# The sixth late conditioning chunk multiplied in the attention stage, the third expert's weights asked for in its old place

**Profile.** How to read it: one execution, slowest core, us unless ns; L and a number is a source line. 1 busy time by engine, 2 the same in 40 slices (tenths; PEclk the granted TensorE clock), 3 DMA queues, 4 the chain that set the end, 5 groups by cost and what they waited for, 6 DMA issues and landing times.

```text
span 762.7 us, 9761 instructions
## 1 busy us (share of the span) xinstructions
PE 730.6 (96%) x3883; PEld 485.9 (64%) x3883; DVE 354.0 (46%) x798; ACT 188.0 (25%) x412; POOL 58.8 (8%) x69
## 2 busy tenths in 40 slices
PE   6999999998889999999989999999999999999996
PEld 4677778786524434343334886788888888885442
DVE  2125666785721212121121876364276656567445
ACT  5014323533511111111011338131321111111002
POOL 3033660040000000000001000000000000000000
PEclk9999999999999999999999999999999999999999
DMA  9998956956999999999999963123454645443401
GB/s 339 339 339 249 396 192 222 354 205 261 351 377 415 416 414 416 418 413 415 419 409 368 371 227 111 46 66 111 151 181 135 197 146 185 157 175 111 165 28 58
DMA packets 78250, 197.27 MB, mean 259 GB/s; under 512 B 3343, under 2 KB 38520, under 8 KB 72312
## 3 DMA queue, kind: packets, MB, share of 16 engines
q1 hardware_dynamic: 77248, 195.37, 68.6%
q10 hardware_dynamic: 664, 0.80, 0.4%
q0 software_dynamic: 288, 0.41, 0.3%
HBM read 195.33 MB, written 1.05 MB: 257 GB/s over the span
## 4 chain that ended last, share of the span: by engine, by line
PE 75%; SPq 10%; DMA 7%; DVE 5%; ACT 1%; issue 1%; POOL 1%; DVEq 0%; ACTq 0%
PE ps L1502 18%; PE ps L1218 9%; PE ps L777 9%; PE ps L1563 9%; PE ps L1294 5%; PE ps L903 4%; PE ps L1127 4%; SPq L572 4%; PE ps L914 2%; DMA arena<-in_w_up 2%; DMA ring<-in_w_ada 2%; SPq L578 2%; PE ps L1089 2%; PE ps L1099 2%; DMA ring<-in_w_in 2%; PE ps L1303 2%
## 5 line engine op out<-in xcount | busy, mean ns | idle before, releaser
L1218 PE MATMUL ps<-ring,arena 128*64 128x512 f32 x352 | 77.6, 593 | 3.1 <-DMA ring<-in_w_up 2.5
L903 PE MATMUL ps<-hs,ring 128*128 128x256 f32 (+1 forms) x288 | 66.2, 384 | 1.0 <-DMA ring<-in_w_in 1.0
L903 PEld LDWEIGHTS ps<-hs,ring 128*128 128x128 f32 (+1 forms) x288 | 52.7, 187 | 12.7 <-issue 3.8
L1218 PEld LDWEIGHTS ps<-ring,arena 128*64 128x64 f32 x352 | 26.3, 137 | 52.5 <-issue 52.5
L2848 DVE SCALAR_TENSOR_TENSOR arena<-arena,own_rows,ps 128x256 f32<-128x256 f32 x16 | 7.7, 480 | 106.8 <-ACT arena L1884 106.8
L777 PE MATMUL ps<-hs,ring 128*128 128x256 f32 x240 | 53.3, 381 | 0.3 <-PE ps L777 0.3
L777 PEld LDWEIGHTS ps<-hs,ring 128*128 128x128 f32 x240 | 45.2, 190 | 7.1 <-issue 0.9
L1502 PE MATMUL ps<-ring,hs 128*128 128x256 f32 x176 | 41.7, 380 | 0.9 <-DVE xT L2727 0.9
L1502 PE MATMUL ps<-ring,mixT 128*128 128x256 f32 x176 | 41.7, 380 | 0.0
L1502 PE MATMUL ps<-arena,mixT 128*128 128x256 f32 x176 | 41.6, 379 | 0.0
L1294 PE MATMUL ps<-ring,arena 128*64 128x512 f32 x176 | 40.2, 598 | 1.0 <-issue 0.5
(11 more groups left out here) (483 smaller groups left out, 1215.5 us busy)
## 6 DMA issues: line engine op xcount, KB each, us to landing
ring<-in_w_down SPq DMA_DIRECT2D x23, 1024.0 KB, 18.1
ring<-in_w_gate_up SPq DMA_DIRECT2D x22, 1024.0 KB, 7.2
ring<-in_w_gate SPq DMA_DIRECT2D x18, 1024.0 KB, 17.1
ring<-in_w_up SPq DMA_DIRECT2D x18, 1024.0 KB, 17.9
ring<-in_w_ada SPq DMA_DIRECT2D x5, 3072.0 KB, 12.9
ring<-in_w_down SPq DMA_DIRECT2D x5, 2048.0 KB, 8.1
ring<-in_w_in SPq DMA_DIRECT2D x9, 1024.0 KB, 17.1
ring<-in_w_ada SPq DMA_DIRECT2D x16, 512.0 KB, 9.3
```

Source lines behind the costliest of these rows:

```text
L903: last = pe.matmul(o[0:n, 0:L], lhsT=w[:, k, lo:lo + n], rhs=h[:, k, :], start=k == 0, stop=k == KT - 1)
L1218: last = pe.matmul(ps[WIN * h:WIN * (h + 1), 0, :].rearrange("p (g n) -> p g n", g=2), lhsT=xw[:, u, k, :], rhs=expert_gate_up(2 * n + h, ...
```

**Old kernel.**

- measured, median of 3: 768.13 us (764.64 to 768.38)
- profiled execution, its span: 762.7 us
- TensorE busy: 730.6 us, 96%
- VectorE busy: 354.0 us, 46%
- TensorE granted clock, mean: 0.999
- attention's last projections and softmax: to 150 us
- output projection, from its first product: 150.11 us
- routing and gather: 187 to 204 us
- first team of experts: from 204.44 us
- last team's gate and up products: from 403.24 us

**Computes.**

```python
mod = (jax.nn.silu(c) @ w_ada[l] + b_ada[l])[:, None, :]
shift_m, scale_m, gate_m, shift_f, scale_f, gate_f = jnp.split(mod, N_MOD, axis=-1)
h = rms_norm(x, g_mix[l]) * (1.0 + scale_m) + shift_m
x = x + gate_m * hybrid_mixer(h, w_in[l], ...)      # two kinds of attention, 8 heads each, then w_out
h = rms_norm(x, g_ffn[l]) * (1.0 + scale_f) + shift_f
x = x + gate_f * hierarchical_moe(h, ...)           # 32 experts, 2 of one group for each token
return rms_norm(x, g_final)
...
# second block: linear recurrences, w_out, then a dense feed-forward of width 2816
```

**Modification.** Chunk 5 is asked for as soon as chunk 3's products have left slot 0, its products stand behind the logits of pair 5 on TensorE, and VectorE's bias step for it ahead of the sums of squares and of the logits of pair 5. Expert 0's weights, whose home is slot 0, wait for those products. Expert 2's weights are asked for where chunk 5 was, once the last projection has released slot 2. In the routing stage three matmuls whose result is not used stand where the products stood, and the copy, the transpose and the addition for the row fall away.

```diff
-          ("ada", 2, 1, 1), ("ada", 3, 1, 0), ("in", 4, 1, 2), ("ada", 4, 1, 1), ("ada", 5, 1, 2),
+          ("ada", 2, 1, 1), ("ada", 3, 1, 0), ("in", 4, 1, 2), ("ada", 4, 1, 1), ("ada", 5, 1, 0),
...
             sp.wait_ge(ada_rows_done, 6)
             load_ada(4)
+            sp.wait_ge(ada_rows_done, 7)
+            load_ada(5)
             sp.wait_ge(ada_rows_done, 8)
             load_out(0)
...
             load_down(1)
             load_down(3)
+            sp.wait_ge(ada_rows_done, 9)
             load_gate_up(0)
             load_down(0)
             sp.wait_ge(tile_ready, IN_UNITS[4])
-            load_ada(5)
+            load_gate_up(2)
+            load_down(2)
             sp.wait_ge(ob_done, 2)
             load_half(1, 1)
...
             load_half(4, 0)
-            sp.wait_ge(ada_rows_done, 9)
-            load_gate_up(2)
-            load_down(2)
...
             logits_of(5)
-            pe.wait_ge(mod_ready, ADA_N + 1)
+            ada_rows(5)
             features(4, 2 * P)
             pe.wait_ge(sums_ready, SUMS["b"])
+            pe.wait_ge(mod_ready, ADA_N + 2)
             pe.matmul(ps[:, 7, 0:L], lhsT=ones[:], rhs=sq[:, 4, :], start=True, stop=True).then_inc(ssq_ready, 1)
...
                       skip_group_check=True).then_inc(rank_done, 1)
-            w = weights("ada", 5, KT, ada_width(5))
-            chunk_there("ada", 5)
-            for k in range(PE_K):
-                quarters(6, silu_b[:, k, :], w[:, k, :], k == 0)
-            pe.wait_ge(ada_pool_ready, 6)
-            quarters(6, ones[:, 0:Q], w[:, PE_K, :], last=True).then_inc(ada_rows_done, 1)
+            stay_warm(3)
...
-                        if b == 0 and j == 6:
-                            pe.wait_ge(row_taken, 8)
...
-            act.wait_ge(ada_rows_done, 9)
-            act.activation(late_row, ps[:, 6, 0:ada_width(5) // 4], ACT.Copy).then_inc(row_taken, 1)
...
             own(2)
+            add_bias(5)
             ve.wait_ge(pv_taken, 8)
             ve.tensor_tensor(sq[:, 4:6, :], sq[:, 4:6, :], sq[:, 6:8, :], ALU.add).then_inc(dve_step, 1)
...
-            ve.wait_ge(row_taken, 8)
-            ve.transpose(late_row, late_row).then_inc(dve_step, 1)
-            own()
-            ve.tensor_tensor(mod[:, 42:48], late_row[:, 0:192:Q], parA[:, b_lo + 42:b_lo + 48], ALU.add).then_inc(mod_ready, 1)
-            ve.wait_ge(mod_ready, ADA_N + 2)
```

More of the change, by code:

```diff
@@ L265, in build @@
         tmp_cols = cut(14240, L)
-        late_row = cut(14496, 192)
         route = cut(14752, 624)
```

**Outcome.** Slower: a run takes 0.88% more time than it did.

| | before | changed |
|---|---|---|
| median | 768.25 us (764.64 to 768.83, 4 runs) | 774.30 us (769.74 to 777.39, 4 runs) |
| ratio to before | | 1.0088, interval 1.0063 to 1.0114 |
| span of the profiled execution | 762.7 us | 767.5 us |
| that execution's own time | | 769.74 us |
| output projection starts | 150.11 us | 154.11 us |

The kernel is slower by 6.1 us in the medians. The profiled execution of the changed kernel is its fastest, 769.74 us; the other three took 774.38, 777.39 and 774.21 us.

What follows compares the result with a forecast made beforehand. TensorE was taken to bound the kernel to 137 us, VectorE's softmax to about 150, with transfers busy from about 209. 768.1 + 3.5 - 0.2 = 771.4 us, put at 771.0 for downward scatter, range 767 to 774.5.

Steps and rivals of the forecast that it cites:

- the sum: Whole kernel: 768.1 us before, plus 3.5 at the output projection, minus 0.2 in routing, gives 771.4, put at 771.0.
- The delay by order: Attention stage: VectorE, in program order, does the new bias step and two sums first, starting pair-5 logits 4.0 us late.
- VectorE's later wait of 0.51: Ahead of the pair-6 logits: VectorE's 0.51 us wait for TensorE absorbs delay, so 3.5 us reach the output projection.
- The transfers: Expert weights: moving expert 2's 3 MB leaves the later stream as long as before; team 14's 2.16 us wait stays.
- The 0.2 us forecast as a gain: Near 210 us: dropping the copy, transpose and addition gives back perhaps 0.2 us.

**Why the prediction was wrong.**

Forecast were 771.0 us and most likely no change beyond 0.5%; measured were 774.3 us against 768.25, a ratio of 1.0088, and 775.25 against 767.25 when timed again. The first lies just inside the stated range of 767 to 774.5 us, the second outside it; the range reached that far by its width, not for the cause that filled it.

**The main cause was not in the sum.** The prediction costed TensorE's products, VectorE's bias step and the transfers. It left out the third engine that works on the chunk, and so put this term at nothing. GpSimd folds three row tiles of it, 8.3 us of work, and since the chunk arrives 38 us earlier, this work moved from 159 us to 121 us, where VectorE scales attention's probabilities (four scalings for one pair of heads, in two rows of two). In a profiled execution of 776.52 us these two rows took 1.76 and 3.20 us instead of 0.55 each, TensorE waited 2.93 us for a small transpose behind them, and its granted clock then stood at 0.50, 1.2 GHz, from 128 to 134 us. Holding GpSimd back until those scalings were done, with nothing else changed, brought the changed kernel from 8.0 us over the kernel before (775.25 against 767.25) to 2.4 us (769.66 against 767.23): 5.6 us of the loss, a difference between two timings each beside the kernel before, hang on when that folding runs. Without the folding it was 2.8 us.

The 5.6 us cannot all be put down to that added wait. Two other edits left the folding where it is and changed the program only behind it, expert 2's weights back in their old place and five unused matmuls in routing; they took 4.4 and 4.1 us over the kernel before, and in their traces TensorE stood idle behind the scalings for only 0.48 and 0.24 us. So some 3.8 of the 8.0 us go with the long form of the meeting, which was also absent when only later parts of the program were changed.

The rows that would have put the folding in the sum stood in the trace of the kernel before: GpSimd's folding of chunk 4 ran from 106.7 to 110.2 us, and VectorE's rows of scalings there took 1.07 and 0.89 us, not the 0.55 that they took at 122 us with GpSimd idle (GpSimd's timeline, then VectorE's, kernel before):

```profile
108.81 0.62 POOL L740 TENSOR_TENSOR ring<-ring,silu_c 128x256 f32<-128x256 f32 x1
109.50 0.72 POOL L742 TENSOR_TENSOR ring<-ring 128x256 f32<-128x256 f32 x1
```

```profile
108.50 1.07 DVE L2256 TENSOR_SCALAR arena<-arena 128x128 f32<-128x128 f32 x2
...
109.68 0.89 DVE L2256 TENSOR_SCALAR arena<-arena 128x128 f32<-128x128 f32 x2
...
122.47 0.55 DVE L2256 TENSOR_SCALAR arena<-arena 128x128 f32<-128x128 f32 x2
...
123.35 0.55 DVE L2256 TENSOR_SCALAR arena<-arena 128x128 f32<-128x128 f32 x2
```

The Trainium skill, in "SBUF — State Buffer", under "Who interferes with whom", says that VectorE and GpSimd share a pair of SBUF ports by an exclusive lock, held for a whole instruction, so that the other is blocked and not slowed in proportion, and that scalings of one input (`tensor_scalar`) can take it and operations with two inputs in SBUF contend with a GpSimd instruction that reads SBUF, while reductions on this chip never contend. The trace agrees: in the execution of 776.52 us three of the four scalings took 1.56, 1.71 and 1.57 us, some 0.3 us alone, and the rows ended about 0.15 us behind a GpSimd instruction; an addition with two inputs took 1.51 us for 0.56, and reductions beside a GpSimd instruction kept their 0.61 us.

**Why it costs little or 6 us.** In the execution of 769.74 us of the changed kernel one of the four scalings waited for a GpSimd instruction (1.12 us), in that of 776.52 us three. The same folding with a start 1.02 us ahead of the reciprocal that opens the scalings delayed TensorE by at most 0.27 us, and with 1.22 us ahead by 2.93 us, in two executions of one kernel. In the four other traces that have the folding at this place, with starts 0.66 to 0.92 us ahead, TensorE was idle for 0.23 to 0.48 us; one of them is the kernel before with such a folding put in, and it cost nothing (767.39 against 767.54). Eight of nine executions of the changed kernel took 774.2 us or more; only two of the nine have a trace, so that the seven others of 774.2 us or more went the same way is inferred from their times. What moves the start by such tenths, between executions and between kernels that differ only later, stays open.

**The delay by order was right, and its size nearly.** That VectorE works in program order and so takes the pair-5 logits (attention's scores for the sixth pair of heads) late was forecast for 141.1 us and came at 141.12. That it fits to the hundredth is luck: TensorE's products ended at 139.41 and not at 139.1, and the bias step and the sums behind them took 1.7 us and not 1.9. Of the 4.0 us I let VectorE's later wait of 0.51 absorb a part; this step was wrong, since that wait stayed at 0.51, behind ScalarE, whose copy of a projection tile stands behind the late exponentials. The stretch from the pair-5 logits to the output projection grew by 3.73 us. With the bias step moved behind these logits it grew by 1.87, and with only the products put into the kernel before by 1.87, so half is TensorE's work and half VectorE's order.

**The transfers were right.** They had run dry at 208 us before team 0 released the next weights, and in the changed kernel they did so from 201 to 206 us (share 0.02), so taking 3 MB out ahead of that could not shorten what follows. Team 14 waited 1.89 us for its weights, after 2.16. With expert 2's weights put back to their old place the transfers stayed busy there (share 1.00), team 14 waited 1.9 us and the stretch to the output projection was the same 17.72 us as in the changed kernel; that kernel took 770.74 us, and its fastest execution 769.78 us, where the changed kernel's was 769.74. The 0.2 us forecast as a gain from the dropped copy, transpose and addition did not show: from the gather to team 0's first product it took 7.79 us before and after.

**The clock was not in the sum either.** In routing it fell from 193.0 to 196.3 us in the first profile and cost 0.9 us. The Trainium skill, in "TensorE: Matmul & The Clock Gate", on what is actually happening, says that the clock follows how busy the engine has lately been; the trace agrees in that the falls came behind gaps of 2.93, 1.79 and 1.50 us. But the last two stood in other executions with the clock at 1.00 throughout, and 2.4 us of unused matmuls in the routing gap of the kernel before left its mean clocks at 0.993 to 0.999. I give no rule for when it falls.

**What to carry to other kernels.**

When a load is moved, move every consumer of it in your sum: here the 8.3 us of GpSimd work that hang on the arrival cost more than the products that the change was about (5.6 us by when it ran, 1.87 us for the products). A GpSimd instruction is not free beside VectorE's SBUF work; look at who waits for those VectorE instructions, and let GpSimd start behind them by a wait rather than by when a transfer lands. And look at several executions: the first one profiled was the only one of nine without the larger part of the loss. Read a small edit's effect in the trace too: two edits that touch only later stages took some 3.8 us off the changed kernel's loss, though neither touches the folding.

**What the runs showed of the hardware.**

- VectorE's pair of scalings, 0.55 us alone, took up to 3.20 us beside GpSimd's element-wise operations of 1.47 to 1.80 us; in five traces GpSimd began 0.66 to 1.02 us ahead and TensorE was delayed by at most 0.48 us, in a sixth it began 1.22 us ahead and TensorE waited 2.93 us.
- A gap of 2.93 us on TensorE was followed by a granted clock of 0.50 for over 6 us (128 to 134, and 0.61 in the next): the delay of the pair-5 logits came to 5.67 us, about twice the gap.
- Executions of the kernel before with mean clocks of 0.999 took 765.4 to 766.7 us, with 0.994 they took 767.5 to 768.8: some 2 us of its scatter go with TensorE's clock.
